# Band attention units with feature-major outputs: values stationary, probabilities scaled ahead of their transposes

## The diff under test

In a band unit VectorE now takes the reciprocal of each block's sum and scales the probabilities in place ahead of the transposes. The product has 64 value columns (one head) stationary and 128 columns of transposed probabilities moving; head 0 goes to partitions 0 to 63 of the accumulator, head 1 to 64 to 127, alternating. The output is then feature-major as it is; ScalarE copies it as the hi part, VectorE subtracts for the lo part, block by block. The transposes of the band outputs (OT, the third of Tail, and those after the last unit) go. A_STEPS itself is as it was:

```diff
@@ ScalarE, walk of a unit @@
+                    elif name == "AV" and kind == "A":
+                        n = rows(arg)
+                        at_least(act, av_done, u * QB + (arg + 1))
+                        act.activation(out_block(oa_hi, u, "A", slice(P * arg, P * arg + n)), out_columns(arg), ACT.Copy
+                                       ).then_inc(oa_split, 1)
...
@@ VectorE, walk of a unit @@
+                    elif name == "T" and kind == "A" and arg != (QB - 1, 1):
+                        i, m = arg
+                        b, n = i % 2, keys(i)
+                        at_least(dve, exped, u * JOBS + (2 * i + m + 1))
+                        done(dve.reciprocal(r_sum[:, b, m:m + 1], sums[:, b, m:m + 1]))
+                        settle()
+                        dve.tensor_scalar(prob[b][m][:, 0:n], prob[b][m][:, 0:n], r_sum[:, b, m:m + 1], None, ALU.mult
+                                          ).then_inc(p_normed, 1)
...
                     elif name == "AV":
                         i, b, np_ = arg, arg % 2, rows(arg)
-                        if i == QB - 1:
+                        if kind == "A":
+                            at_least(dve, oa_split, (u + (-NB)) * QB + (i + 1))
+                            cols = slice(P * i, P * i + np_)
+                            dve.tensor_tensor(out_block(oa_lo, u, "A", cols), out_columns(i),
+                                              out_block(oa_hi, u, "A", cols).bitcast(F32), ALU.subtract
+                                              ).then_inc(out_free, 1)
+                        elif i == QB - 1:
                             sample_outputs()
-                        elif kind == "A":
-                            at_least(dve, exped, u * JOBS + (2 * i + 2))
-                            done(dve.reciprocal(r_sum[0:np_, b], sums[0:np_, b]))
-                            settle()
-                            at_least(dve, av_done, u * QB + (i + 1))
-                            for m in range(2):
-                                last = dve.tensor_scalar(o_tm[par][0:np_, i, 64 * m:64 * m + 64], outp[0:np_, 64 * m:64 * m + 64],
-                                                         r_sum[0:np_, b, m:m + 1], None, ALU.mult)
-                            last.then_inc(out_free, 1)
...
@@ TensorE, walk of a unit @@
                     elif name == "T":
                         i, m = arg
-                        if i == QB - 1:
+                        if kind == "A":
+                            at_least(pe, p_normed, (u + (-NB)) * JOBS + (2 * i + (m if i < QB - 1 else 0) + 1))
+                        elif i == QB - 1:
                             at_least_alone(pe, exped, (u + 1) * JOBS)
-                        elif kind == "A":
-                            at_least_alone(pe, exped, u * JOBS + (2 * i + m + 1))
...
-                        at_least(pe, out_free, u * QB + i)
+                        if kind == "B" or i == 0:
+                            at_least(pe, out_free, u * QB + i)
+                        elif i == QB - 1:
+                            at_least(pe, out_free, u * QB + 1)
...
+                        if kind == "A":
+                            for j in range(i + 1):
+                                for m in range(2):
+                                    c = slice(64 * m, 64 * m + 64)
+                                    if i < QB - 1:
+                                        v, p_t, n = v_tm[:, j, c], probT[m][:, P * j:P * j + P], i + 1
+                                    elif j < QB - 1:
+                                        v, p_t, n = cv[:, P * j + 64 * m:P * j + 64 * m + 64], probT[0][:, P * j + 64 * m:P * j + 64 * m + 64], QB
+                                    else:
+                                        v, p_t, n = v_tm[0:SMP, j, c], probT[1][0:SMP, c], QB
+                                    last = pe.matmul(out_columns(i)[c, :], v, p_t, start=(j == 0), stop=(j == n - 1))
...
-                            for m in range(2 if kind == "A" else 1):
-                                c = slice(64 * m, 64 * m + 64) if kind == "A" else slice(0, P)
-                                for j in range(i + 1):
-                                    last = pe.matmul(outp[:, c], probT[m][:, P * j:P * j + P], v_tm[:, j, c],
-                                                     start=(j == 0), stop=(j == i))
...
@@ TensorE, after the last unit @@
-            outputs_ready(Count(NU - 1), "A")
-            pe.wait_ge(turn_free, TURN_END)
-            out_main(1)
-            project(Count(PJ_GATE + 5), Count(PC_GATE + 10), act_hi, act_lo)
-            pe.wait_ge(turn_free, TURN_END + 1)
-            out_tail(1).then_inc(turned, 1)
```

More of the change, by code:

```diff
@@ L173, in encoder_layer @@
     BY_POOL, BY_VECTOR = (0, 1, 3, 4, 6), (2, 5, 7)
-    A_TURNS, B_TURNS = 15, 11
+    A_TURNS, B_TURNS = 14, 11
     JOBS = 2 * (QB - 1) + 1
     TURN_A = B_TURNS * NB - 1
-    TURN_END = TURN_A + A_TURNS * NA
+    TURN_END = TURN_A + A_TURNS * NA + 1
     with ExitStack() as ctx:
@@ L302, in encoder_layer @@
         av_done, out_free = sem("av_done"), sem("out_free")
+        p_normed, oa_split = sem("p_normed"), sem("oa_split")
         o_squared = sem("o_squared")
@@ L335, in out_block, with out_columns @@
             return x[:, bass.ds(n.value(), 1), cols].rearrange("p a n -> p (a n)")
+        def out_columns(i):
+            return outp[:, P * i:P * i + P] if i < QB - 1 else outp[:, 0:SMP]
         def block_of(x, n):
@@ L344, in turn_base @@
                 return u * B_TURNS + (-1) if u.const else u
-            return (u + (-NB)) * A_TURNS + TURN_A
+            a = u.const - NB
+            return Count(a * A_TURNS + TURN_A + (1 if a else 0))
         @block.sync
@@ L513, in unit @@
                 outs = out_a if kind == "A" else out_b
-                for name, arg, t in walk(steps, prev is not None):
+                for name, arg, t in walk(steps, prev == "B"):
                     if name == "k" and arg % 4 == 3:
@@ L715, in unit, with out_hi @@
                         at_least(act, turned, turns + (t + 1))
-                        out_hi(u + (-1), prev, turn[:, 0:SEQ], slice(0, SEQ))
-                    elif name == "Tail" and prev is not None:
+                        out_hi(u + (-1), turn[:, 0:SEQ], slice(0, SEQ))
+                    elif name == "Tail" and prev == "B":
                         at_least(act, tail_copied, u)
-                        out_hi(u + (-1), prev, turn[:, 2 * P:2 * P + SMP], slice(SEQ, T))
+                        out_hi(u + (-1), turn[:, 2 * P:2 * P + SMP], slice(SEQ, T))
+                    elif name == "AV" and kind == "A":
[3 more added lines that the diff above has]
+                                       ).then_inc(oa_split, 1)
                 if kind == "B":
                     square_output(QB - 1)
[L723 to L729, removed]
+            def out_hi(u, src, cols):
+                act.activation(out_block(mid_hi, u, "B", cols), src, ACT.Copy, scale=gcol[:, G_SUBL:G_SUBL + 1]
+                               ).then_inc(o_hi, 1)
             unit(Count(0), "B", 0, None)
@@ L758, in _ @@
             gate(Count(4), Count(PC_GATE + 8))
-            act.wait_ge(turned, TURN_END + 1)
-            out_hi(Count(NU - 1), "A", turn[:, 0:SEQ], slice(0, SEQ))
             gate(Count(5), Count(PC_GATE + 10))
-            act.wait_ge(turned, TURN_END + 2)
-            out_hi(Count(NU - 1), "A", turn[:, 2 * P:2 * P + SMP], slice(SEQ, T))
             with act.Fori(0, KB - 3) as it:
@@ L1055, in sample_outputs @@
                     r0, r1 = r_sum[0:SMP, 0, 0:1], r_sum[SMP:P, 0, 0:1]
[L1056 to L1061, removed]
-                        settle()
-                        dve.scalar_tensor_tensor(out=o, in0=o_second[:, :], scalar=neg_lam[0:SMP, :], in1=o,
-                                                 op0=ALU.mult, op1=ALU.add).then_inc(out_free, 1)
-                for name, arg, t in walk(steps, prev is not None):
+                    done(dve.tensor_scalar(o_second[:, :], outp[SMP:P, 0:P], r1, None, ALU.mult))
+                    done(dve.tensor_scalar(o, outp[0:SMP, 0:P], r0, None, ALU.mult))
+                    settle()
+                    dve.scalar_tensor_tensor(out=o, in0=o_second[:, :], scalar=neg_lam[0:SMP, :], in1=o,
+                                             op0=ALU.mult, op1=ALU.add).then_inc(out_free, 1)
+                for name, arg, t in walk(steps, prev == "B"):
                     if name == "k" and arg % 8 == 7:
@@ L1076, in unit @@
                         dve.tensor_copy(v_tm[0:SMP, QB - 1], turn[0:SMP, 0:P])
-                        if prev is None:
+                        if prev != "B":
                             dve.tensor_copy(k_tm[0:SMP, QB - 1], turn[0:SMP, P:2 * P]).then_inc(turn_free, 1)
@@ L1081, in unit @@
                             at_least(dve, o_hi, u * 2)
-                            out_lo(u + (-1), prev, turn[:, 2 * P:2 * P + SMP], slice(SEQ, T))
```

(69 more changed lines are left out.)

## The program it belongs to

```python
def band_attention(q, k, v, q_pos, k_pos, rel_table):
    s = jnp.einsum('bnqhd,bnkhd->bnhqk', q, k).astype(jnp.float32) * (HEAD_DIM ** -0.5)
    ...
    s = jnp.where(band_mask(q_pos, k_pos)[None, :, None], s + bias[None], MASK_VALUE)
    p = jax.nn.softmax(s, axis=-1).astype(v.dtype)
    return jnp.einsum('bnhqk,bnkhd->bnqhd', p, v)
...
    mix = (g_a * (oa @ w_branch_a[i]) + g_b * (ob @ w_branch_b[i])) @ w_out[i]
```

## Where the time went without the edit

| What | Before |
| --- | --- |
| Median of 3 runs | 1178.62 us |
| Profiled execution: time, span | 1179.02 us, 1177.3 us |
| TensorE matmul busy | 1151.8 us, 98% |
| VectorE busy | 487.3 us, 41% |
| ScalarE busy | 425.9 us, 36% |
| Chain that ended last, TensorE's share | 91% |
| One step of projection (six matmuls) in the chain | 0.80 us |

### One profiled run, no edit

How to read it: one execution, slowest core, us unless ns; L and a number is a source line. 1 busy time by engine, 2 the same in 40 slices (tenths; PEclk the granted TensorE clock), 3 DMA queues, 4 the chain that set the end, 5 groups by cost and what they waited for, 6 DMA issues and landing times.

```text
span 1177.3 us, 23187 instructions
## 1 busy us (share of the span) xinstructions
PE 1151.8 (98%) x8374; PEld 1094.8 (93%) x8374; DVE 487.3 (41%) x910; ACT 425.9 (36%) x905; POOL 508.6 (43%) x424
## 2 busy tenths in 40 slices
PE   8999999999999999999999989999999999999897
PEld 7888888888888889999999989999999999999897
DVE  2655555656534341112352276215413421541665
ACT  5344444454443444332233253213212221222342
POOL 3545544453444333333445454534444444444541
PEclk8999999999999999999999999999999999999899
DMA  5233422222232222232222212322222222222122
GB/s 158 82 92 93 137 75 82 89 89 69 84 93 75 92 75 63 81 101 80 81 84 86 63 54 72 99 81 82 87 81 80 80 86 84 80 80 81 53 72 81
DMA packets 167338, 98.82 MB, mean 84 GB/s; under 512 B 8801, under 2 KB 162650, under 8 KB 167282
## 3 DMA queue, kind: packets, MB, share of 16 engines
q1 hardware_dynamic: 159538, 82.05, 24.0%
q0 software_dynamic: 7744, 16.02, 4.2%
HBM read 88.57 MB, written 11.02 MB: 85 GB/s over the span
## 4 chain that ended last, share of the span: by engine, by line
PE 91%; DVE 5%; ACT 1%; issue 1%; POOL 0%; DVEq 0%; ACTq 0%
PE proj L1353 75%; PE turn_out L1525 3%; PE score L1443 3%; PE turn_out L1504 2%; PE turn_out L1520 1%; DVE wide L1219 1%; PE turn_out L1389 1%; PE turn_out L1475 1%; PE score L1450 1%; DVE hT L1248 1%; PE score L1381 1%; ACT prob L679 1%; DVE prob L1043 1%; PE turn_out L1537 1%; DVE act_lo L1237 1%
## 5 line engine op out<-in xcount | busy, mean ns | idle before, releaser
L463 POOL TENSOR_TENSOR w_lo<-w_raw,w_hi 128x512 fp32r<-128x512 f32 x292 | 394.4, 1354 | 587.8 <-ACT w_hi L627 587.6
L1353 PE MATMUL proj<-act_hi,w_hi 128*128 128x288 f32 x1600 | 362.5, 308 | 8.8 <-DVE act_lo L1237 3.5
L1353 PE MATMUL proj<-act_lo,w_hi 128*128 128x288 f32 x1600 | 344.4, 297 | 0.0
L1353 PE MATMUL proj<-act_hi,w_lo 128*128 128x288 f32 x1600 | 343.6, 297 | 0.0
L627 ACT ACTIVATE w_hi<-w_raw 128x512 fp32r<-128x512 f32 x292 | 182.3, 628 | 380.9 <-PE proj L1353 379.2
L1353 PEld LDWEIGHTS proj<-act_hi,w_hi 128*128 128x128 f32 x1600 | 255.0, 190 | 29.8 <-issue 16.6
L1353 PEld LDWEIGHTS proj<-act_lo,w_hi 128*128 128x128 f32 x1600 | 259.0, 190 | 0.0
L1353 PEld LDWEIGHTS proj<-act_hi,w_lo 128*128 128x128 f32 x1600 | 258.8, 190 | 0.0
L1353 PE MATMUL proj<-mid_hi,w_hi 128*128 128x288 f32 x640 | 137.3, 296 | 0.0
L1353 PE MATMUL proj<-mid_hi,w_lo 128*128 128x288 f32 x640 | 137.3, 295 | 0.0
L1353 PE MATMUL proj<-mid_lo,w_hi 128*128 128x288 f32 x640 | 137.3, 295 | 0.0
(11 more groups left out here) (207 smaller groups left out, 1110.7 us busy)
## 6 DMA issues: line engine op xcount, KB each, us to landing
w_raw<-w_in SPq DMA_DIRECT2D x72, 256.0 KB, 3.0
w_raw<-w_up SPq DMA_DIRECT2D x64, 256.0 KB, 2.8
w_raw<-w_down SPq DMA_DIRECT2D x64, 256.0 KB, 2.8
w_raw<-w_gate SPq DMA_DIRECT2D x32, 256.0 KB, 2.7
w_raw<-w_branch_b SPq DMA_DIRECT2D x16, 256.0 KB, 2.9
w_raw<-w_out SPq DMA_DIRECT2D x16, 256.0 KB, 2.8
w_raw<-w_ple_gate SPq DMA_DIRECT2D x16, 256.0 KB, 2.9
out<-k_tm POOLq DMA_DIRECT2D x12, 256.0 KB, 3.8
```

The source lines that it names most:

```text
L463: pool.tensor_tensor(w_lo[:, slot], w_raw[:, slot], w_hi[:, slot].bitcast(F32), ALU.subtract).then_inc(lo_done, 1)
L1353: last = pe.matmul(out[:, h], w[:, slot, at], x[:, k, HALF * h:HALF * h + HALF], start=(k == 0 and s == 0), stop=(k == blocks - 1 and s == 2))
```

## Forecast, written ahead of the run

The prediction took TensorE, busy 98% of the span, to bound the kernel. Waits for scaling (+14.5 us), removed transposes (-2.5) and overlapping products (-5) summed to +7, or 1185.6 us, range 1178.5 to 1193.

## On the chip

The kernel now needs 0.59% more time.

The changed kernel takes 1185.04 us (median of 5 runs, 1183.82 to 1186.0) against 1178.51 us of the kernel before (5 runs): ratio 1.0059, 95% interval 1.0047 to 1.0072. It is slower by 6.5 us, a small loss whose interval excludes 1, inside the forecast range and 0.6 us from the forecast time.

The account below looks back on a forecast made before the run.

Parts of the forecast that it names:

- TensorE sets the time: Whole kernel: TensorE is busy 98% of the span, so TensorE work taken out or made to wait moves the end.
- blocks 2 and 4 would wait about 1.5 us each: Band units: their scaling stands on VectorE behind outputs 1 and 3, so TensorE waits 1.5 us, twice a unit.
- block 3's transposes would wait only 0.6 us: Band units: scaling stands behind two sample biases of 0.76 us; two projection steps (1.6) just cover these, about 0.6 shows.
- all four band units lose alike: Waits for scaling at blocks 2, 3 and 4: 3.6 us in each of four units, 14.5 us in all.
- products alternating between the column halves would be shorter: Value products in band units: consecutive products go to different column halves, which can overlap as the scores' row halves do.
- half of that gain: Value products take half the scores' overlap gain (1.06 us against 4 x 0.44): about 1.3 us a unit, 5 in all.
- the removed transposes are worth 2.5 us: Band units' outputs: four transposes of 0.11 us and a short one go, about 0.6 us a unit, 2.5 in all.
- the sum of +7 us: Whole kernel: waits +14.5, removed transposes -2.5, shorter products -5, giving 1185.6 us; slower by over 0.2% had chance 0.81.

## Looking back

### Why the prediction was right, and where its terms were off

The main cause of the measured loss of 6.5 us is the order on VectorE. The transposes of the probabilities must now wait for their scaling, and VectorE does a block's scaling where the step list puts the transposes: for blocks 2 and 4 right behind the output of the block before (ScalarE's copy, then VectorE's subtraction), which waits for that block's products. TensorE has nothing between those products and those transposes, so it stands idle 1.32 and 1.42 us a unit. With the scalings of blocks 2 and 4 moved ahead of those outputs, and nothing else of the work changed, the ratio to the kernel before went from 1.0059 to 0.9973, and TensorE's waits for scaling from 16.6 to 5.7 us.

Point by point:

- That TensorE sets the time held. TensorE did 2.4 us less work in a unit and waited 3.9 us more, and a unit grew by 1.4 us, from 35.5 to 36.9.
- That blocks 2 and 4 would wait about 1.5 us each, behind the outputs of blocks 1 and 3, held: 1.32 and 1.42 measured. The scaling could have run long before. In the changed kernel the exponential of block 4 ended at 411.74 us, VectorE stood idle for 4.49 us ahead of the output of block 3, and it reached block 4's scaling at 416.93, behind that output. The Trainium skill, "TensorE: Matmul & The Clock Gate", section "Architectural detail: the array is 16× 32×32, not 1× 128×128", says that ScalarE and VectorE take their instructions strictly in order; the trace agrees, with 5.2 us between the two.
- That block 3's transposes would wait only 0.6 us, since two projection steps cover the sample's biases ahead of its scaling, was the term mis-sized: 1.30 were measured. With the scaling alone put on the kernel before, they wait 0.81: two biases of 0.75, a reciprocal, 0.49 of scaling, 0.14 until the first transpose and short gaps, less the two projection steps of 1.6. The rest was a wait that the prediction did not see: the output of block 2 stands on ScalarE behind block 3's exponentials and held the sample's biases back by about half a microsecond on VectorE. Putting VectorE's part of that output behind the biases, on top of the two moved scalings, brought the wait from 1.28 to 1.01 us; the ratio went from 0.9973 to 0.9969, which the runs do not tell apart.
- That all four band units lose alike (3.6 us of waits each) was wrong. The first lost 2.9 us on balance, twice a later one, since it still turns a mixer B output (0.64 us of transposes not saved) and block 1's scaling waits behind that (0.49).
- That products alternating between the column halves would be shorter held, but "half of that gain", 1.3 us a unit and 5 in all, was too little. It also does not quite come out of its rows: the scores took 1.06 us where the transposes' rate gives 1.76, 40% less, and half of that on products of 5.6 us a unit (40 passes of 0.108 and the sample's 1.31) is 1.1. Block 3's 16 passes went from 1.73 to 1.05 us, the sample's products from 1.31 to 0.88, and block 2's from 1.48 to 0.81 in the run with both scalings and the output of block 2 moved, where nothing hides their end. Blocks 2, 3 and the sample alone give 1.8 us a unit, 7 us in all.
- That the removed transposes are worth 2.5 us fits their 0.44 and 0.20 us a unit, but the first band unit saves none; the fourth saving lies behind the last unit.

So the sum of +7 us came out as +6.5 because two errors cancelled: waits of 16.6 us where 14.5 were forecast, and products that saved more than the 5 us forecast. The closeness of the number is luck; the direction is not: with either error alone the sum is +9 (16.6 - 2.5 - 5) or +5 (14.5 - 2.5 - 7), slower both times. The scaling put alone on the kernel before cost 1.26%, and the whole change 0.59%, so the rest of the change is a gain.

What the alternation is worth was measured too: with the same products in another order, all of one head and then all of the other, block 3's passes took 1.52 us instead of 1.05 and the sample's 1.73 instead of 0.88, and the kernel took 1.0114 of the time before instead of 1.0059. The half of the accumulator changes with the column half, and no run separates the two. The Trainium skill, "TensorEngine Tiling (Array Packing)", section "Key Properties", says that different tiles of the array can load weights and multiply in parallel; the trace agrees, 0.066 us a pass in block 3 alternating against 0.095 in a row.

### What to carry to other kernels

When an operation is put on another engine ahead of a TensorE step, look at what stands before it in that engine's own order, not only at its length: 0.4 to 0.5 us of scaling cost 1.3 to 1.4 because an output came first, and its input had been ready for 5 us or more. When a change moves work between engines, walk the step list for each engine and mark every pair that TensorE runs without a step between. A change that loses as a whole can hold a gain: here the changed kernel with the scalings of two blocks moved came out 0.27% faster than the kernel before.

### What the runs showed of the hardware

In these runs float32 products on two column halves were fastest where consecutive products change halves: 16 passes of 128 columns took 1.05 us alternating and 1.52 in two runs of eight. Twenty passes of 64 columns took 0.88 us alternating and 1.73 in two runs of ten, longer than the 1.31 of ten passes of 128 columns on the full width. Between the end of a scaling on VectorE and the first transpose that waits for it the chains show 0.14 us in every run. TensorE's granted clock stayed at 1.00, the upper of its two levels (2.4 GHz), through the units with three waits of 1.3 to 1.4 us each.
